# Two-part products with a 512-column operand in the projections of both mixers, and a new order of the first loads

## The edit

`mm2` replaces `mm3` in mixer a's two query blocks and all nine blocks of mixer b: hi and lo of one operand are stored next to each other and stream together as 512 columns against the other's hi, so that hi\*hi lands in the left half of a bank and hi\*lo in the right; lo\*hi (256 columns) adds to the left half. A block takes four banks instead of two. ScalarE copies the left half out, then VectorE adds the right half. At the start the sync queue loads x and then weight units only; ScalarE loads the identity, the one-hot table and the gains (now 7 transfers); GpSimd loads the bias rows; the compression weights come after the tables are made. The gains are turned between the two row tiles, and the bias tables are made after half of the first block. In mixer a the last key block is cut in parts, with the compression steps between them.

```diff
+def mm2(pe, out, hi, lo, both, start):
+    pe.matmul(out, hi, both, start=start, stop=False, skip_group_check=True)
+    return pe.matmul(out[:, 0:S], lo, both[:, 0, :], start=False, stop=True, skip_group_check=True)
+
+def project_wide(pe, m, n, bank, src, norm=None, after=None):
+    for half in range(2):
+        if norm is not None:
+            wait_rows(pe, m, norm, half)
+        pe.wait_ge(m.lo_done, n + half + 1)
+        wh, wl = m.WH[:, slot(n + half), :], m.WL[:, slot(n + half), :]
+        for i in range(4):
+            for k in range(4):
+                kt = 4 * half + k
+                at = head_pair(i)
+                ins = mm2(pe, m.pb[bank + i][:, :], at(wh, k), at(wl, k), src[:, :, kt, :], kt == 0)
+            if i == 3:
+                ins.then_inc(m.unit_used, 1)
+            if after is not None and (half, i) in after:
+                after[half, i]()
+
+def left_half_scalar(act, out, bank, scale, view=lambda row: row):
+    return act.activation(out, view(bank[:, 0:S]), ACT.Copy, scale=scale)
+
+def right_half_vector(dve, out, bank, scale, view=lambda row: row):
+    return dve.scalar_tensor_tensor(out=out, in0=view(bank[:, S:2 * S]), scalar=scale, in1=out, op0=ALU.mult, op1=ALU.add)
...
 def project_a_tensor(pe, m):
...
-    project_turned(pe, m, n, 0, heads, src, 0)
-    project_turned(pe, m, n + 2, 2, heads, src)
-    pe.wait_ge(m.s("a_left_out"), 1)
+    project_wide(pe, m, n, 4, m.HT, 0, {(0, 3): lambda: tables_tensor(pe, m)})
+    pe.wait_ge(m.s("tables_copied"), 4)
+    project_wide(pe, m, n + 2, 0, m.HT)
     pe.wait_ge(m.s("a_right_out"), 1)
...
-    compress_scores_tensor(pe, m)
-    turn_gate_a_tensor(pe, m)
-    compress_values_tensor(pe, m)
-    pe.wait_ge(m.s("gelu1_steps"), 1)
-    project_keys_a_tensor(pe, m, n + 9, 4, lambda: score_pair_a_tensor(pe, m, 1))
+    project_keys_a_part(pe, m, n + 9, 4, 0, 0)
+    compress_scores_tensor(pe, m, 0)
+    project_keys_a_part(pe, m, n + 9, 4, 0, 1)
+    compress_scores_tensor(pe, m, 1)
+    project_keys_a_part(pe, m, n + 9, 4, 0, 2)
+    turn_gate_a_tensor(pe, m)
+    project_keys_a_part(pe, m, n + 9, 4, 0, 3)
+    compress_values_tensor(pe, m)
+    project_keys_a_part(pe, m, n + 9, 4, 1, 0)
+    score_pair_a_tensor(pe, m, 1)
+    for k in range(1, 4):
+        project_keys_a_part(pe, m, n + 9, 4, 1, k)
     compress_turn_tensor(pe, m)
...
 def project_kv_tensor (mixer b)
-                mm3(pe, m.pb[bank][:, i * S:(i + 1) * S], m.WH[:, sl, at], m.WL[:, sl, at],
-                    m.HTH[:, kt, :], m.HTL[:, kt, :], kt == 0 and i == 0)
+                mm2(pe, m.pb[bank + i][:, :], m.WH[:, sl, at], m.WL[:, sl, at], m.HT[:, :, kt, :], kt == 0)
...
-                ins = mm3(pe, m.pb[bank + 1][:, t * S:(t + 1) * S], lhs_v(m.HTH[:, kt, :], t),
-                          lhs_v(m.HTL[:, kt, :], t), m.WH[:, sl, at], m.WL[:, sl, at], kt == 0 and t == 0)
+                ins = mm2(pe, m.pb[bank + 2 + t][:, :], rows_by_parity(m.HTH[:, kt, :], t),
+                          rows_by_parity(m.HTL[:, kt, :], t), m.W[:, :, sl, at], kt == 0)
...
 def project_b_scalar(act, m):
...
-        ins.then_inc(evac, 1)
+        for i in range(4):
+            left_half_scalar(act, *evacuation_b(m, c, i)).then_inc(m.s("left_half"), 1)
...
 def project_b_vector(dve, m):
...
+        for i in range(4):
+            dve.wait_ge(m.s("left_half"), 8 + 4 * c + i + 1)
+            ins = right_half_vector(dve, *evacuation_b(m, c, i))
+        ins.then_inc(m.s("b_block_out"), 1)
...
+    m.HT, m.OT = sb("turned", [P, 2, KT, S], F32R), sb("second", [P, 2, KT, S], F32R)
+    m.HTH, m.HTL, m.OTH, m.OTL = m.HT[:, 0], m.HT[:, 1], m.OT[:, 0], m.OT[:, 1]
+    m.W = sb("units", [P, 2, 3, ULEN], F32R)
...
 gpsimd:
+            first_loads_gpsimd(pool, m)
             pool.wait_ge(m.s("neghalf_set"), 2)
             norm_gpsimd(pool, m, 0)
+            setup_dma(pool, m)
             tables_gpsimd(pool, m)
-            setup_dma(pool, m)
 scalar:
-            table_loads_scalar(act, m)
+            first_loads_scalar(act, m)
...
-            split_ahead(act, m, split_hi, "a_in", 1, 2)
+            split_ahead(act, m, split_hi, "a_in", 1, 3)
             tables_scalar(act, m)
+            compress_loads_scalar(act, m)
 vector:
                 norm_scale_vector(dve, m, 0, m.XR, m.HN, t)
+            gain_columns_vector(dve, m)
 tensor:
-            setup_tensor(pe, m)
-            norm_tensor(pe, m, 0, m.HN)
-            tables_tensor(pe, m)
+            pe.wait_ge(m.s("ident_in"), 16)
+            norm_tensor(pe, m, 0, m.HN, (0,))
+            gain_columns_tensor(pe, m)
+            norm_tensor(pe, m, 0, m.HN, (1,))
```

More of the change, by code:

```diff
@@ L292, in wait_rows @@
     pe.wait_ge(m.s("norm_lo"), ROW_NORMS[k][1] + 2 * half + 2)
-FFN_GAIN = (1, 4, 5, 8)
+FFN_GAIN = (2, 3, 5, 8)
 FFN_X = (1, 3, 5, 7)
@@ L665, in out_residual @@
     residual_tile(dve, m, None, {"a_out": 0, "b_out": 2, "c_out": 5}[stage], first_unit(stage) + 3, t)
-N_FIRST = 10
+N_GAINS = 7
 def first_loads_sync(sp, m):
-    i = m.i
     for t in range(TT):
[L676 to L684, removed]
+        sp.dma_start(m.XR[:, t, :], m.i["x"][0, t * P:(t + 1) * P, :]).then_inc(m.x_in[t], 16)
 def setup_dma(pool, m):
@@ L704, in setup_dma, with first_loads_scalar, first_loads_gpsimd, compress_loads_scalar @@
         pool.dma_start(dst, src).then_inc(m.consts_in, 16)
-def table_loads_scalar(act, m):
+def first_loads_scalar(act, m):
     i = m.i
+    act.dma_start(m.IDENT[:, :], i["c_ident"]).then_inc(m.s("ident_in"), 16)
     act.dma_start(m.HOT, i["c_hot"]).then_inc(m.s("table_inputs_in"), 16)
[L711 to L715, removed]
+    gains = [(i["norm_mix"], 2), (i["norm_ffn"], 2), (i["kv_norm"], 1), (i["ffn1_norm_2"], 1), (i["mem_norm_2"], 1),
+             (i["mix_norm_2"], 1), (i["ffn2_norm_2"], 1)]
+    assert len(gains) == N_GAINS
+    g = 0
+    for src, n in gains:
+        rows = src.rearrange("(k p) -> k p", p=P) if len(src.shape) == 1 else src.rearrange("g (k p) -> (g k) p", p=P)
+        act.dma_start(m.GROW[g * KT:(g + n) * KT, :], rows).then_inc(m.s("gains_in"), 16)
+        g += n
+def first_loads_gpsimd(pool, m):
+    i = m.i
+    pool.wait_ge(m.s("mask_row_set"), 1)
+    pool.dma_start(m.RB[0:32, :], i["rel_bias"]).then_inc(m.s("table_rows_in"), 16)
+    pool.dma_start(m.HOTI, i["c_hot_idx"]).then_inc(m.s("table_rows_in"), 16)
+    pool.dma_start(m.RBI[:, :], i["rel_bias_2"]).then_inc(m.s("table_rows_in"), 16)
+def compress_loads_scalar(act, m):
+    i = m.i
+    for dst, src in ((m.A.W1K, i["a_w1_k"]), (m.A.W1V, i["a_w1_v"])):
+        act.dma_start(dst, src[0].rearrange("(u p) n -> p u n", p=P)).then_inc(m.s("w1_in"), 16)
 def setup_vector(dve, m):
@@ L722, in setup_vector, with gain_columns_vector, gain_columns_tensor @@
     dve.memset(m.NEGHALF[:, 2:3], -1.0).then_inc(m.s("neghalf_set"), 1)
+def gain_columns_vector(dve, m):
     dve.wait_ge(m.s("gains_turned"), 1)
     dve.tensor_copy(m.GC[:, :], m.pb[7][:, 0:72]).then_inc(m.s("gains_set"), 1)
-def setup_tensor(pe, m):
-    pe.wait_ge(m.s("first_in"), 16 * N_FIRST)
+def gain_columns_tensor(pe, m):
+    pe.wait_ge(m.s("gains_in"), 16 * N_GAINS)
     pe.transpose(m.pb[7][:, 0:72], m.GROW[:, :], m.IDENT[0:72, 0:72]).then_inc(m.s("gains_turned"), 1)
 def tables_tensor(pe, m):
-    pe.wait_ge(m.s("table_inputs_in"), 64)
+    pe.wait_ge(m.s("norm_lo"), 4)
+    pe.wait_ge(m.s("table_inputs_in"), 16)
+    pe.wait_ge(m.s("table_rows_in"), 48)
     for c in range(3):
         w = W_ALL // 3
-        ins = mm(pe, m.pb[4 + c][0:HEADS, 0:w], m.RB[:, :], m.HOT[:, c * w:(c + 1) * w], True)
+        ins = mm(pe, m.pb[c][0:HEADS, 0:w], m.RB[:, :], m.HOT[:, c * w:(c + 1) * w], True)
     ins.then_inc(m.s("tables_made"), 1)
-    pe.wait_ge(m.s("gains_set"), 1)
-    mm(pe, m.pb[7][0:8, 0:W_IDX], m.RBI[:, :], m.HOTI, True).then_inc(m.s("tables_made"), 1)
+    mm(pe, m.pb[3][0:8, 0:W_IDX], m.RBI[:, :], m.HOTI, True).then_inc(m.s("tables_made"), 1)
 def sliding(table, start, step, dims):
@@ L813, in project_a_sync, with project_keys_a_tensor, project_keys_a_part @@
             n += 1
-def project_keys_a_tensor(pe, m, n, bank, between=None):
+def project_keys_a_tensor(pe, m, n, bank):
     for half in range(2):
-        if half == 1 and between is not None:
-            between()
+        for k in range(4):
+            project_keys_a_part(pe, m, n, bank, half, k)
+def project_keys_a_part(pe, m, n, bank, half, k):
+    if k == 0:
         pe.wait_ge(m.lo_done, n + half + 1)
[L822 to L826, removed]
-                mm3(pe, m.pb[bank][:, i * S:(i + 1) * S], m.WH[:, sl, at], m.WL[:, sl, at],
-                    m.HTH[:, kt, :], m.HTL[:, kt, :], kt == 0 and i == 0)
[L829 to L833, removed]
+    sl, kt = slot(n + half), 4 * half + k
+    for i in range(2):
+        at = slice(k * 512 + i * P, k * 512 + (i + 1) * P)
+        mm3(pe, m.pb[bank][:, i * S:(i + 1) * S], m.WH[:, sl, at], m.WL[:, sl, at], m.HTH[:, kt, :], m.HTL[:, kt, :],
+            kt == 0 and i == 0)
```

(115 more changed lines are left out.)

51 lines of the change are left out of this document (18 added, 33 removed).

## The program it belongs to

```python
def first_block(x, ...):
    h = rmsnorm(x, norm_mix[0])
    # mixer a: queries (1024 columns), compressed, selected and window keys and values
    # (6 x 256 columns), 48 gate columns
    p = h @ a_w_in[0]
    x = x + nsa_attention(p, ...)            # then a feed-forward network
    # mixer b: three dilations; shared keys and values from one norm, queries from another
    kv = rmsnorm(x, kv_norm) @ kv_w          # 3 blocks of 512 columns
    q = rmsnorm(x, norm_mix[1]) @ b_w_q[0]   # 6 blocks of 512 columns
    x = x + dilated_attention(q, kv, ...)    # then a feed-forward network
```

## The kernel as it stood

| what | value |
|---|---|
| profiled execution, time / span | 1361.17 us / 1359.4 us |
| TensorE matmul busy | 1313.2 us, 97% |
| VectorE / ScalarE busy | 814.2 us, 60% / 652.4 us, 48% |
| mean granted TensorE clock | 0.988 of full |
| x lands (first half, second half), by the squares that follow it | 5.2 us, 7.0 us |
| first weight unit lands, by its hi split | 15.25 us |
| hi split / lo split of one unit | 1.9 us / 2.3 us |
| two 128x256 copies out of PSUM, ScalarE / VectorE (mixer b) | 0.64 us / 0.75 us |
| mixer b's projections, first matmul to last | about 380 to 485 us |

### One profiled run, no edit

How to read it: one execution, slowest core, us unless ns; L and a number is a source line. 1 busy time by engine, 2 the same in 40 slices (tenths; PEclk the granted TensorE clock), 3 DMA queues, 4 the chain that set the end, 5 groups by cost and what they waited for, 6 DMA issues and landing times. The chain is left out here.

```text
span 1359.4 us, 19322 instructions
## 1 busy us (share of the span) xinstructions
PE 1313.2 (97%) x7309; PEld 1096.1 (81%) x7309; DVE 814.2 (60%) x1207; ACT 652.4 (48%) x944; POOL 251.4 (18%) x335
## 2 busy tenths in 40 slices
PE   5999999999999999999999999999999999999997
PEld 4997678888799987788788788888877767788886
DVE  4437765555564477565555755556888756655554
ACT  4327754444443467544444654445443674544442
POOL 3520110000000022102000389602275120100000
PEclk8989999999989999999999999999999999999999
DMA  9961346555445642566755555654535234665550
GB/s 340 214 100 32 109 152 217 190 190 190 155 155 186 184 112 64 174 216 152 246 185 165 173 189 185 216 185 155 186 110 166 97 124 125 199 196 188 191 192 39
DMA packets 155419, 225.82 MB, mean 166 GB/s; under 512 B 13027, under 2 KB 107499, under 8 KB 155356
## 3 DMA queue, kind: packets, MB, share of 16 engines
q1 hardware_dynamic: 141296, 208.99, 49.1%
q0 software_dynamic: 9744, 11.55, 4.2%
q10 hardware_dynamic: 4316, 4.43, 1.0%
HBM read 223.59 MB, written 1.27 MB: 165 GB/s over the span
## 5 line engine op out<-in xcount | busy, mean ns | idle before, releaser
L197 PE MATMUL bank<-units_hi,turned_hi 128*128 128x512 f32 (+1 forms) x840 | 326.2, 388 | 3.2 <-DVE turned_lo L365 1.8
L199 PE MATMUL bank<-units_hi,turned_lo 128*128 128x512 f32 (+1 forms) x840 | 320.4, 381 | 0.0
L198 PE MATMUL bank<-units_lo,turned_hi 128*128 128x512 f32 (+1 forms) x840 | 320.1, 381 | 0.0
L526 DVE TENSOR_TENSOR units_lo<-raw_units,units_hi 128x2048 fp32r<-128x2048 f32 x96 | 222.1, 2314 | 155.3 <-ACT units_hi L480 155.3
L180 DVE TENSOR_TENSOR units_lo<-raw_units,units_hi 128x2048 fp32r<-128x2048 f32 (+2 forms) x103 | 233.0, 2267 | 120.5 <-ACT units_hi L172 120.4
L172 ACT ACTIVATE units_hi<-raw_units 128x2048 fp32r<-128x2048 f32 (+2 forms) x103 | 193.3, 1884 | 126.1 <-PE bank L199 118.7
L480 ACT ACTIVATE units_hi<-raw_units 128x2048 fp32r<-128x2048 f32 x96 | 183.5, 1912 | 104.5 <-PE bank L199 95.6
L197 PE MATMUL bank<-units_hi,second_hi 128*128 128x512 f32 (+1 forms) x576 | 225.0, 391 | 3.6 <-DVE second_lo L1280 1.9
L199 PE MATMUL bank<-units_hi,second_lo 128*128 128x512 f32 (+1 forms) x576 | 222.8, 387 | 0.0
L198 PE MATMUL bank<-units_lo,second_hi 128*128 128x512 f32 (+1 forms) x576 | 222.5, 386 | 0.0
L197 PEld LDWEIGHTS bank<-units_hi,turned_hi 128*128 128x128 f32 x840 | 159.5, 190 | 36.9 <-issue 3.5
(11 more groups left out here) (325 smaller groups left out, 1669.5 us busy)
## 6 DMA issues: line engine op xcount, KB each, us to landing
raw_units<-in_ffn_w_up SPq DMA_DIRECT2D x88, 512.0 KB, 4.7
raw_units<-in_ffn_w_in SPq DMA_DIRECT2D x88, 512.0 KB, 4.7
raw_units<-in_ffn_w_down SPq DMA_DIRECT2D x22, 1024.0 KB, 5.0
raw_units<-in_ffn_w_out SPq DMA_DIRECT2D x22, 1024.0 KB, 5.0
raw_units<-in_w_in SPq DMA_DIRECT2D x18, 1024.0 KB, 5.1
raw_units<-in_b_w_q SPq DMA_DIRECT2D x12, 1024.0 KB, 5.2
raw_units<-in_a_w_in SPq DMA_DIRECT2D x10, 1024.0 KB, 11.3
raw_units<-in_kv_w SPq DMA_DIRECT2D x6, 1024.0 KB, 5.2
```

Of the source, the lines that this page charges most:

```text
L197: pe.matmul(out, lh, rh, start=start, stop=False, skip_group_check=True)
L198: pe.matmul(out, lh, rl, start=False, stop=False, skip_group_check=True)
L199: return pe.matmul(out, ll, rh, start=False, stop=True, skip_group_check=True)
L526: dve.tensor_tensor(m.WL[:, slot(n0 + j), :], m.RAW[:, slot(n0 + j), :], m.WH[:, slot(n0 + j), :].bitcast(F32), ALU.subtract).then_inc(m.l ...
```

## A guess before measuring

TensorE was taken to bound the kernel where the change acts (busy 97% of the span). 1360.4 - 4.5 (products) - 4 (opening) + 1.2 (eviction) - 0.7 (interleaving) = 1352.4 us, range 1348.0 to 1356.5.

## Measured

The kernel needs nearly the same time, 0.25% less.

The changed kernel takes 1357.34 us (median of 12 runs, 1355.04 to 1362.68), the one before 1360.96 us in the runs beside it (12 runs, 1359.27 to 1362.42). The ratio is 0.9975 with a 95% interval of 0.9967 to 0.9983: faster by 3.4 us, between 2.3 and 4.5 us. Forecast were 1352.4 us and 1348.0 as the lower bound of the range, 1356.5 as the upper.

A forecast was written before the change was run, and what follows sets the result against it.

The forecast's parts named there:

- the earlier start of TensorE: Opening of the kernel: first product 6 us earlier, about 2 us given back by the bias tables, net 4 us gained.
- the sign: Whole kernel: faster, with chance 0.89; within 0.2% 0.06, slower 0.05.
- its two large terms: The wide products in both mixers, 4.5 us less, and the earlier opening, net 4 us less.
- TensorE starts near 15 us, 6 us earlier: Opening: with loads reordered and rows scaled before the gains, first product near 15 us instead of 21.1 us.
- The tables give back about 2 us: Opening: bias-table products, 3.3 us at the low clock in waiting time, move onto the path, about 2 us back.
- Nothing behind the opening takes a gain back: After the opening: unstated assumption; the sum counts the opening's net 4 us in full.
- A product gains 0.013 us, 352 of them 4.5 us: Both mixers' projections: one wide and one narrow matmul, 0.347 us, replace three narrow, 0.360 us; all on the path.
- The rival by which the two-piece operand streams slower: Wide products: 0.03 us slower each, 6 us dearer; with later tables delaying first attention, about 1364 us; slower had chance 0.05.
- The doubled eviction costs 1.2 us at the end of mixer b: Attention's wait for mixer b's last block: 0.9 us for two copies becomes about 2.1 us for four with additions.
- The interleaving gives up to 1 us: Mixer a's key block mixed with the compression steps: may give up to 1 us; the sum has 0.7 us.

## Review

### Why the prediction missed, and what the gain consists of

The forecast was 8.4 us faster, with 1352.4 us; measured are 3.4 us, 1357.34 us. The main cause: the earlier start of TensorE, put at 4 us net, brought nothing, because the bias-table products and the halved clock behind them cost 4.9 us on the path and not 2; and the wide products, put at 4.5 us, were worth about half of that by their steps. The 3.4 us that were won come from a part of the change that the prediction put at 0.7 us, the interleaving of mixer a's last key block with the compression steps. Without it the kernel took 1361.07 us, no less than before. That the forecast had the sign right is luck: all the rest of the change, with its two large terms, brought nothing that the runs can tell from zero (-1.1 to +1.5 us).

- **TensorE starts near 15 us, 6 us earlier.** It started at 16.43 us instead of 21.11, 4.7 us earlier. The step was right, with a size 1.3 us too large: VectorE's split of the first unit (2.3 us) had to end before it could make the lo rows.
- **The tables give back about 2 us.** This is the step that failed most. The prediction read their 3.3 us as time at the low clock and put 2 us for them on the path. But before the change the granted clock over them was 1.00 already (15.86 to 19.12 us), and at full clock they took as long again: they held TensorE from 24.62 to 27.81 us, 3.2 us. Behind them the clock was halved for 3.4 us, which costs another 1.7 us and was not in the sum. 4.7 us were won and 4.9 us spent; the first product of the third block starts at 46.39 us, before it was 46.38 us. With the table products cut to 16 columns the low clock behind them was gone and that product started at 42.72 us.
- **Nothing behind the opening takes a gain back.** The prediction took this for granted. With the table products cut to 16 columns the kernel still took 1357.25 us: bias rows of mixer a, whose last transfer is issued near 90 us whatever the opening does, land near 95.5 us, and the compressed softmax waits for them. With these rows left out as well it took 1352.66 us and attention started 3.6 us earlier. In the changed kernel itself this floor lies just below the path: with only the rows left out it took 1355.73 us against 1357.34, with intervals that overlap, and TensorE's wait before attention stayed at 1.6 us.
- **A product gains 0.013 us, 352 of them 4.5 us.** The count was right and the sign too; the size was not. The step fell from 0.360 to 0.3533 us, 0.0067 us each, 2.3 us in all. The duration of a wide matmul was taken from rows where all are wide; between narrow ones it takes 0.235 us, not 0.227. With the wide matmul cut in two the kernel took 1358.12 us, 0.8 us more, with intervals that overlap: the 2.3 us are read from the trace, and the times of whole runs do not confirm them. Grouping four wide and four narrow brought the step to 0.3505 us, so the alternation explains a part; storing the operand in one piece changed nothing. The rival by which the two-piece operand streams slower, and makes the kernel slower, did not come about either.
- **The doubled eviction costs 1.2 us at the end of mixer b.** It costs 1.0 us: TensorE waits 1.92 us for VectorE's addition, before it was 0.89 us for ScalarE's copy. This step was right.
- **The interleaving gives up to 1 us.** It gives 3.7 us. With the key block put back in one piece, and all else as changed, the kernel took 1361.07 us, as before the change (1360.96). It acts on the clock and on a wait. Before, TensorE's clock fell to 1.2 GHz for 10.2 us in the row of small compression products, and with the block put back for 6.8 us, with a wait of 2.2 us for VectorE's compressed values; with parts of the key block between them it stays at 2.4 GHz from 85 to 110 us, and 1.6 us come back as a wait before attention.

Mixer b gives less than its products promise. From its first product to the scores behind its last block it takes 108.99 us, before 108.71 us. The products win 1.9 us (288 times 0.0067), the wait takes 1.0 us back, and in these two traces the low clock at its start lies over 5.7 us of products instead of 3.4, another 1.1 us. That last part is not the change's: in the changed kernel with only the late bias rows of mixer a left out, the low clock ended before the first product, and the stretch took 106.46 us.

The terms as measured are 0 for the opening, which holds the 64 wide products of mixer a (0.4 us), 1.9 for the 288 of mixer b, -1.0 for the eviction and 3.7 for the interleaving. They make 4.6 us, where the whole is 3.4 us with an interval that ends at 4.5. The difference of 1.2 us is of the size of the low clock's share in mixer b, which varies from run to run; that it is this is not shown.

### What to carry to other kernels

Work that fills a wait is free only there: before moving it behind the wait, count its full duration, at the clock that the rows grant it, and look at the clock that follows it, and before counting an earlier start, look for a later step whose time does not move with it (here a transfer issued near 90 us whatever the opening did). Where many small products with waits between them stand next to a block of large ones, mix them; the halved clock behind them can cost more than the waits. Take the cost of an instruction from rows where its neighbours are those that it will have.

### What the runs showed of the hardware

- A wide matmul (512 columns) takes 0.227 us among wide ones, 0.235 us in turn with narrow ones, and 0.2325 us in groups of four (0.93 us for four). Both widths have about 0.013 us beside their columns at 2.4 GHz (0.227 - 0.2133 and 0.120 - 0.1067 us). The Trainium skill, "TensorE: Matmul & The Clock Gate", section "Wait — 56ns, not 53.3ns?", has a fixed 2.5 ns per matmul; in these streams, with a weight load before each matmul, the trace shows about five times that.
- Eight table matmuls with 33 rows and 16 or 8 columns of weights took 3.2 us at full clock, and the clock fell to half 0.8 us after the next large product had begun, although TensorE was busy without a gap by the profile.
- A row of products with 60 columns kept the clock at the level that it found: 128 took 14.4 us at full clock in the changed kernel, and 96 took 20.7 us at half clock behind a wait of 18.4 us, with TensorE busy without a gap both times.
- Six transfers of 128 KB issued on ScalarE's queue at 54 us held ScalarE for 20.8 us, and on GpSimd the first five took 0.8 us each and the sixth was held for 17 to 22 us in each kernel that loads them there. The Trainium skill, "DMA: Bandwidth & Descriptors", section "Issuing engines are not separate DMA queues", calls the time to start a transfer usually small beside the transfer; GpSimd's first five agree, against a median of 11.3 us to landing in the changed kernel, and the held ones do not. What held them was not tried.
- The low clock at the start of mixer b lasted 3.4, 6.8 or 10.2 us in different kernels with the same code there, which moves a single profile by up to 2.8 us (5.7 us of its products at half clock in the changed kernel, none in another).
